# The reciprocal of the key norms, taken with time on the partitions

### What is the reference?

```
r, zw, k, v, za, zg = split(z)                      # z = shifted rms_norm(x) @ w_in
w_log = -softplus(-(w0 + tanh(zw) @ w2)) - 0.5
a = sigmoid(a0 + za @ a2)
kk = k * k_k                                         # 8 heads of 64 features
kk = kk / maximum(sqrt(sum(kk * kk, over the 64 features of a head)), 1e-12)
k = k * (1 + (a - 1) * k_a)
```

### Which lines change?

Before, a product with a 128x128 block of ones per head sums the squares over a head and spreads the sum to all of its features; ScalarE takes the root of 128x1024, VectorE the maximum and the reciprocal of 128x1024. After, eight products with the squares as the stationary side and a 128x2 head indicator as the moving side give the sums with time on the partitions, 16 numbers a partition. Root, maximum and reciprocal are of 128x16. ScalarE copies the inverse out to 128x1024 (each number 64 times), eight transposes turn it back into PSUM, between the halves of the next keys' block (or at once, in the last pair), and VectorE multiplies the keys by it from PSUM. The second low-rank product, which writes the same PSUM tile, waits for that multiplication and not for the root.

```diff
             def first_gates(p):
                 act.wait_ge(norms_kk, p + 1)
-                act.activation(root, ps_a[:, :], ACT.Sqrt).then_inc(rooted_kk, 1)
+                act.activation(norm_by_time[:, :, :].rearrange("p t e -> p (t e)"), ps_a[:, 0:2 * TILES], ACT.Sqrt).then_inc(rooted_kk, 1)
                 act.wait_ge(low_rank, 3 * p + 1)
                 act.activation(rate, ps_w[:, :], ACT.Sigmoid, bias=pars[p % 2][:, W0:W0 + 1]).then_inc(gates, 1)
+                act.wait_ge(inverse_kk, p + 1)
+                spread = inverse_by_time[:, :, :].rearrange("p t e -> p (t e)").rearrange("p (k o) -> p k o", o=1).broadcast_to([P, 2 * TILES, N])
+                act.activation(wide.rearrange("p (k c) -> p k c", c=N), spread, ACT.Copy).then_inc(widened_kk, 1)
...
-            def multiply(j):
+            def multiply(j, between=None):
                 if j >= BLKS:
+                    if between:
+                        between()
                     return
...
                     for b in range(KB):
                         last = part(j, b, c)
+                    if between and c == cut[0]:
+                        between()
...
-                by_half(ps_a, same_head[:, :], sq).then_inc(norms_kk, 1)
+                for t in range(TILES):
+                    last = pe.matmul(ps_a[:, 2 * t:2 * t + 2], sq[:, t * P:(t + 1) * P], head_of[:, :], start=True, stop=True)
+                last.then_inc(norms_kk, 1)
                 by_half(ps_w, w2a2s[p % 2][0:N, :], wa[0:N, :]).then_inc(low_rank, 1)
-                multiply(j + 3)
-                pe.wait_ge(rooted_kk, p + 1)
+                def spread_inverse():
+                    pe.wait_ge(widened_kk, p + 1)
+                    for t in range(TILES):
+                        last = pe.transpose(ps_a[:, t * P:(t + 1) * P], wide[:, t * P:(t + 1) * P], kept.ident[:, :])
+                    last.then_inc(spread_kk, 1)
+
+                multiply(j + 3, spread_inverse)
+                pe.wait_ge(kk_scaled, p + 1)
                 by_half(ps_a, w2a2s[p % 2][N:P, :], wa[N:P, :]).then_inc(low_rank, 1)
...
+                dve.wait_ge(rooted_kk, p + 1)
+                link(dve.tensor_scalar(norm_by_time[:, :, :], norm_by_time[:, :, :], 1e-12, None, ALU.max))
+                dve.reciprocal(inverse_by_time[:, :, :], norm_by_time[:, :, :]).then_inc(inverse_kk, 1)
                 shift_r(p)
-                dve.wait_ge(rooted_kk, p + 1)
-                link(dve.tensor_scalar(root, root, 1e-12, None, ALU.max))
-                link(dve.reciprocal(root, root))
                 dve.wait_ge(gates, 2 * p + 1)
                 dve.tensor_tensor_scan(csum, keep, rate, 0.0, ALU.mult, ALU.add).then_inc(rates, 1)
                 dve.wait_ge(rates, 2 * p + 1)
                 dve.tensor_tensor(before, csum, rate, ALU.subtract).then_inc(rates, 1)
-                link(dve.tensor_tensor(kk, kk, root, ALU.mult))
+                dve.wait_ge(spread_kk, p + 1)
+                dve.tensor_tensor(kk, kk, ps_a[:, :], ALU.mult).then_inc(kk_scaled, 1)
+                dve.wait_ge(kk_scaled, p + 1)
```

More of the change, by code:

```diff
@@ L212, in project @@
         squares = [work[:, 4 * n:4 * n + 4, :].rearrange("p w (h c) -> p (w h) c", h=NH) for n in range(2)]
-        diff, e_neg, e_before, root, mix = before, rate, before, sq, sq
+        diff, e_neg, e_before, wide, mix = before, rate, before, sq, sq
         zki = csum
@@ L224, in project @@
         norm_root, gain = [kept.mask[:, c] for c in cut], ctx.sb("gain", [P, KB], F32)
-        same_head = ctx.sb("same_head", [P, P], F32)
         pars, w2a2s, g2s = [[ctx.sb(f"{n}{e}", shape, F32) for e in range(2)] for n, shape in (("pair_parameters", [P, 8]), ("w2a2_pair", [P, P]), ("g2_pair", [P, P]))]
         one_less_ka, mu_wg, idx_ln = ctx.sb("one_less_k_a", [P, 1], F32), ctx.sb("mu_wg", [P, 2], F32), ctx.sb("index_ln", [P, 2], F32)
+        norm_by_time, inverse_by_time, head_of = ctx.sb("norm_by_time", [P, TILES, 2], F32), ctx.sb("inverse_norm_by_time", [P, TILES, 2], F32), ctx.sb("head_of_feature", [P, 2], F32)
         st6, mv, sd, rs = ctx.sb("ki_stats", [P, TILES, 6], F32), ctx.sb("ki_mean_var", [P, TILES, 2], F32), ctx.sb("ki_std", [P, TILES], F32), ctx.sb("ki_rstd", [P, TILES], F32)
@@ L243, in project @@
         h_lo_rest = S("h_lo_by_vector_ready")
+        head_cleared = S("head_of_feature_cleared")
         mixed_wg, acted_wg = S("wa_and_g_mixed"), S("wa_and_g_acted")
-        kk_ready, squares_kk, norms_kk, rooted_kk, low_rank, gates, rates, exped = [S(n) for n in ("kk_ready", "kk_squared", "kk_summed", "kk_rooted", "low_rank", "gates", "rates_summed", "exped")]
+        kk_ready, squares_kk, norms_kk, rooted_kk, inverse_kk, widened_kk, spread_kk, kk_scaled, low_rank, gates, rates, exped = [S(n) for n in ("kk_ready", "kk_squared", "kk_summed", "kk_rooted", "kk_inverted", "kk_inverse_widened", "kk_inverse_spread", "kk_normed", "low_rank", "gates", "rates_summed", "exped")]
         r_mixed, v_shifted, v_mixed, gate_copied, factors, stored = [S(n) for n in ("r_mixed", "v_shifted", "v_mixed", "gate_copied", "factors_done", "factors_stored")]
@@ L277, in _ @@
             load_w(2)
-            for dst, src in ((same_head, io["table"][:, CB:CB + P]), (kept.ident, io["table"][:, CI:CI + P]), (mu_wg, io["mu_wg"]), (idx_ln, io["idx_ln"])):
+            for dst, src in ((kept.ident, io["table"][:, CI:CI + P]), (mu_wg, io["mu_wg"]), (idx_ln, io["idx_ln"])):
                 sp.dma_start(dst[:, :], src).then_inc(consts_loaded, 16)
@@ L297, in _ @@
                         load_parameters(p + 2)
-            sp.wait_ge(consts_loaded, 16 * 4)
+            sp.wait_ge(consts_loaded, 16 * 3)
             sp.wait_ge(stored, PAIRS * STORED)
@@ L562, in _ @@
             pe.wait_ge(copied, 2)
-            pe.wait_ge(consts_loaded, 16 * 4)
+            pe.wait_ge(consts_loaded, 16 * 3)
             pe.wait_ge(bias_copied, HEADS)
@@ L630, in _ @@
             dve.memset(kept.eps[:, :], NORM_EPS)
+            dve.memset(head_of[:, :], 0.0).then_inc(head_cleared, 1)
+            dve.wait_ge(head_cleared, 1)
+            for e in range(2):
+                dve.memset(head_of[e * N:(e + 1) * N, e:e + 1], 1.0)
             dve.memset(kept.ones[:, :], 1.0).then_inc(consts_set, 1)
@@ L662, in _ @@
             link(dve.tensor_tensor(before, zv[:, 0:SEQ], zv[:, 1:], ALU.subtract))
-            dve.wait_ge(consts_loaded, 16 * 4)
+            dve.wait_ge(consts_loaded, 16 * 3)
             dve.scalar_tensor_tensor(wa, before, mu_wg[:, 0:1], zv[:, 1:], ALU.mult, ALU.add).then_inc(mixed_wg, 1)
```

### What did one profiled run look like?

One profiled execution on the slowest core, in us unless ns is written; L12 is line 12 of the kernel. 1 busy time (PEld: TensorE's weight loads), 2 busy tenths in 40 slices (PEclk: granted clock), 3 DMA queues, 4 the chain that ended last, 5 costly groups with the idle time before them and its releaser, 6 DMA issues. The chain is left out here.

```text
span 841.8 us, 18331 instructions; the slowest of 8 cores (830.0 to 841.8 us)
## 1 busy us (share of the span) xinstructions
PE 722.7 (86%) x8080; PEld 540.0 (64%) x8080; DVE 478.9 (57%) x727; ACT 301.6 (36%) x482; POOL 176.0 (21%) x114
## 2 busy tenths in 40 slices
PE   3796899988950799999999999999989875998955
PEld 0254777665620379679867887778967634876844
DVE  2643359896695667676732333233243148798883
ACT  2323054343650122322233233233231127675752
POOL 1717134162191000000000000000000003344440
PEclk9558999998985889999999999999997987999977
DMA  8202912514204810021130301010092419898900
GB/s 260 67 13 88 134 61 57 161 40 138 76 25 109 268 53 3 27 48 56 33 96 2 102 3 52 2 52 2 3 326 78 136 67 317 298 329 311 345 4 25
DMA packets 40574, 89.79 MB, mean 107 GB/s; under 512 B 3952, under 2 KB 23824, under 8 KB 35248
## 3 DMA queue, kind: packets, MB, share of 16 engines
q1 hardware_dynamic: 40496, 88.63, 34.9%
HBM read 78.13 MB, written 10.49 MB: 105 GB/s over the span
## 5 line engine op out<-in xcount | busy, mean ns | idle before, releaser
L1416 DVE COPY_PREDICATED inverse_and_transpose<-shape_table_but_identity,ps_level 128x512 f32<-128x512 uint32 (+1 forms) x80 | 53.9, 674 | 142.0 <-PE ps_level L999 120.1
L1278 ACT ACTIVATE level_product<-ps_level 128x256 f32<-128x256 f32 (+1 forms) x80 | 29.0, 363 | 192.7 <-PE ps_level L975 141.2
L1126 PE MATMUL acc_after_side_steps<-x_then_h,w_attention 128*128 128x512 f32 x128 | 66.7, 650 | 25.2 <-DMA w_attention<-w_attn 25.2
L1343 POOL TENSOR_TENSOR state<-state_before_decay,chunk_decays 128x128 f32<-128x128 f32 x32 | 13.8, 432 | 318.5 <-DVE state_before_decay L1435 318.5
L129 PE MATMUL acc<-h_hi,w_hi 128*128 128x512 f32 x160 | 67.8, 424 | 13.8 <-POOL h_lo L459 9.8
L1131 PE MATMUL acc_after_side_steps<-w_attention,x_then_h 128*128 128x128 f32 x512 | 65.4, 281 | 0.0
L131 PE MATMUL acc<-h_lo,w_hi 128*128 128x512 f32 x160 | 65.0, 406 | 0.0
L130 PE MATMUL acc<-h_hi,w_lo 128*128 128x512 f32 x160 | 64.9, 406 | 0.0
L1131 PEld LDWEIGHTS acc_after_side_steps<-w_attention,x_then_h 128*128 128x128 f32 x512 | 59.6, 191 | 2.0
L1690 DVE TENSOR_TENSOR w_lo<-x_then_h,w_hi 128x2048 fp32r<-128x2048 f32 x15 | 49.2, 3310 | 7.7 <-ACT w_hi L1571 7.7
L1126 PEld LDWEIGHTS acc_after_side_steps<-x_then_h,w_attention 128*128 128x128 f32 x128 | 23.4, 201 | 47.0 <-issue 45.2
(11 more groups left out here) (288 smaller groups left out, 1593.5 us busy)
## 6 DMA issues: line engine op xcount, KB each, us to landing
x_then_h<-w_units SPq DMA_DIRECT2D x24, 1024.0 KB, 7.5
w_raw<-w_in SPq DMA_DIRECT2D x19, 512.0 KB, 5.0
w_attention<-w_units SPq DMA_DIRECT2D x9, 1024.0 KB, 8.6
rwkv_factors<-bias_then_factors SPq DMA_DIRECT2D x16, 512.0 KB, 6.8
factors<-rwkv_factors SPq DMA_DIRECT2D x32, 256.0 KB, 4.9
keys<-w_units SPq DMA_DIRECT2D x8, 1024.0 KB, 8.8
w_attention<-w_attn SPq DMA_DIRECT2D x12, 512.0 KB, 7.5
x_then_h<-xT SPq DMA_DIRECT2D x16, 256.0 KB, 8.3
```

Of the source, the lines that this page charges most:

```text
L1126: last = pe.matmul(ps_side[:, 0, :], rows, kept.h[:, b, cut[x]], start=(b == 0), stop=(b == KB - 1))
L1416: dve.copy_predicated(tt[h][s % 2][:, x, :, :], region(l + 1, x), ps_l[h][:, x, :, :]).then_inc(level_added[h], 1)
```

### What were the times without the change?

| | |
|---|---|
| time, median of 3 | 845.05 us (843.46 to 846.25) |
| profiled execution, its own time | 843.12 us |
| its span (slowest core) | 841.8 us; the eight cores 830.0 to 841.8 us |
| PE busy | 722.7 us (86%) |
| DVE busy | 478.9 us (57%) |
| ACT busy | 301.6 us (36%) |
| POOL busy | 176.0 us (21%) |
| granted TensorE clock, core 7 | 0.911 of full speed |

### What was predicted before the run?

TensorE's projection matmuls were taken to set the pace where the change acts. From 845.05 us, 2 us less wait, 1 us from smaller sums and 0 for the last pair gave 842.0 us, range 838.0 to 846.5.

### Faster or slower?

The edit cost 0.84% of the run time.

The changed kernel is slower: 851.2 us (median of 5 runs, 848.94 to 854.0) against 845.05 us; the ratio is 1.0084, with a 95% interval of 1.005 to 1.0117. Its profiled execution took 849.9 us with a span of 848.2 us (core 5, the slowest; the eight cores 838.7 to 848.2 us). DVE is busy for 442.4 us in place of 478.9 us. So the vector time that the change aimed at is gone, and the kernel still lost 6 us. The ratios and mean spans of this document leave out slow executions, in which the cores of one die ran longer at a lower clock (none of the changed kernel's five is one).

The account below looks back on a forecast made before the run.

Parts of the forecast that it names:

- That little of the saved vector time lies on the path in pairs 0 to 2: VectorE, pairs 0 to 2: most of the 6.55 us of reciprocal saved per pair turns into waiting for the second gate.
- Less overlap with GpSimd, so that TensorE waits less for pair 2's squares: Pair 1's vector chain: GpSimd's value mixing overlaps less of it, so TensorE's 6.05 us wait shrinks by 2 us (0 to 4).
- 1 us from smaller sums: TensorE, pair 2: the sums behind the wait, 3.75 us before, get smaller and save 1 us.
- Net there: 0: TensorE: eight turns a pair add 1.04 us, 4.2 us in all; two-column products in place of 512-column ones give back about as much.
- 0 gained, by my estimate, within 3 us: Last pair: the mix starts some 5 us earlier, but the delayed exponentials and contention use that up; 0 gained, within 3 us.
- the strongest way to the other side: Last pair: delayed gate, relus and GpSimd weighting push the last factors 5 us past their present end; slower by over 0.3%: 0.14.
- The rival sum: Whole kernel, last pair 5 us later: about 847 us with the 3 us gained elsewhere, 850 without; slower by over 0.3%: 0.14.

### Why was the prediction wrong?

The forecast was 842.0 us, with a range of 838.0 to 846.5 us; the kernel took 851.2 us. Two causes together make the loss. The main one is TensorE's clock: behind the eight sum products with a moving side of two columns the granted clock fell from 1.00 to 0.50 (from 2.4 to 1.2 GHz), and the matmuls behind them then ran at half speed for some microseconds. With 128 columns streamed in these products (126 of them zeros) and nothing else changed, the mean span over all cores fell from 844.0 to 837.1 us and the ratio to the kernel before went from 1.0084 to 0.9971. The second is the order in the last pair, which made the stretch from its sums to the second stage 47.0 us long in place of 41.8 us; with that pair done as before the mean span fell to 838.8 us, and with both edits to 831.8 us, 0.9911 of the kernel before.

Point by point:

- **That little of the saved vector time lies on the path in pairs 0 to 2** was right. The prediction reasoned that the mix (VectorE's operation that uses the second gate, `a`) cannot start before that gate, which stands behind the next projection block. After the change the mix waits 7.18 and 7.19 us for it in pairs 1 and 2 on core 5, and the saved 6.55 us turned into waiting.
- **Less overlap with GpSimd, so that TensorE waits less for pair 2's squares** was right in its mechanism, and too small. The prediction gave 2 us less wait (0 to 4). The wait went from 6.05 to 1.29 us, 4.8 us less and outside those bounds. From the start of the mix to the end of the chain pair 1 needs 11.9 us in place of 16.2 us: GpSimd's value mixing now ends before the gate comes, the split of weights behind it ends before the next multiplication starts, and that one takes 1.22 us in place of 3.30 us; a second operation that ran beside a split before takes 1.29 us in place of 3.24 us. The Trainium skill (GPSIMD Engine Reference, 8. Key points) says that the two engines share memory interfaces and collide when a VectorE instruction has two operands in SBUF; the rows agree: in the kernel before, the same multiplication of two 128x1024 operands took 2.91 us beside GpSimd in pair 1 and 1.22 us alone in pair 2.
- **1 us from smaller sums** behind that wait came out for another reason. They took 3.75 us at a granted clock of 0.50, to which it had fallen during the 6.05 us wait; at the full clock they took 1.95 us before and 1.92 us after. What was gained is the clock that the shorter wait left up, and not the size of the products.
- **"Net there: 0"**, the TensorE term of pairs 0 to 2, is the first step that failed. It let the small products give back what the eight turns (transposes) of a pair cost. They gave nothing back: 1.92 us for two columns against 1.95 us before, and 2.02 us even with 128 columns, in 16 stationary loads either way, so here it is not the columns that set their price. The turns cost their full 1.03 us: in the first stretch, from pair 0's sums to pair 1's, the kernel with 128 columns streamed is 1.0 us longer than the kernel before (32.3 against 31.4 us). And the prediction had no term for the clock behind products that stream next to nothing. That cost 2.9, 3.0 and 1.5 us in the three stretches between the pairs' sums, 7.4 us in all (changed kernel against the one with 128 columns streamed). Without it the three stretches are together 4.1 us shorter than before (96.4 against 100.4 us), with the turns already paid for. By the Trainium skill (TensorE: Matmul & The Clock Gate, Part 1) the gate goes by how busy the engine has been; in the profile TensorE is busy without a gap from the start of the sums on, for 1.92 us of sums with two columns and 2.02 us with 128, and the clock fell behind the first and not behind the second, so the busy time of the profile does not tell the two apart.
- **"0 gained, by my estimate, within 3 us"**, the last pair, is the second step that failed: it cost 5.2 us. The prediction had named this delay, with 5 us, as the strongest way to the other side, but took it for unlikely. It put the start of GpSimd's weighting about 6 us later; as a mean over the cores it began 9.1 us behind the last sums before and 22.0 us after the change, about 13 us later. It put the mix 5 us earlier; it came 3.0 us earlier (18.1 us behind the sums in place of 21.1 us), since it now waited for the second gate, which came 16.8 us behind the sums in place of 5.3 us. The index products, their relus and the exponentials stand behind that gate, and on core 5 VectorE's last factors waited 6.99 us for the exponentials. TensorE's own wait of 5.09 us for the scaled keys went with a low clock as well, and the second low-rank product took 3.78 us in place of 1.98 us. With all the new work kept, but the last turns written to another tile behind the gate products, so that the gate no longer waits for the scaled keys, the stretch is 41.3 us. So the order is the cause there and not the added work.
- **The rival sum, 847 us with the gains elsewhere and 850 us without them**: the measured 851.2 us lies near the latter. Its 5 us for the last pair were right; that the gains elsewhere did not show is the clock's doing, for which it had no term, so its closeness is in part luck.

By the stretches: 4.1 us saved, 7.4 us lost to the clock and 5.2 us to the last pair's order put the second stage 8.4 us later (with rounding and a start that is 0.1 us earlier). The compared times show 6.2 us of it for the slowest core and 5.6 us for the mean span. Where the remaining 2 to 3 us went is not settled; behind that point the cores of one execution differ by up to 10.6 us.

### What carries over to other kernels?

A small reduction moved onto TensorE's stationary side cost the same here with 2 columns as with 128 (1.92 and 2.02 us), so count its stationary loads. A burst with next to nothing to stream can halve the clock of the dense matmuls behind it; zero columns beside the real ones cost 0.1 us a burst here and kept it up. When an operation is made cheaper by a longer route through other engines, follow each buffer that the route occupies: here the turned values sat in the PSUM tile that the next gate needed, which cost no wait where a projection block ran meanwhile and cost 5 us in the one pair that had no block to hide it. A last round that lacks the filler of the others needs a sum of its own.

### What did the runs show of the hardware?

- The granted clock fell to 0.50 within a stretch in which TensorE was never idle: behind eight sum products of two streamed columns (16 matmul records in 1.92 us), after a wait of 1.3 us that did no harm before. Four matmuls of 64x512 then took up to 3.78 us in place of 1.98 us. It fell at all 24 such bursts (pairs 0 to 2, eight cores). With 128 columns in the same products it fell at one of 24, behind a wait of 2.0 us.
- Before the change the clock fell to 0.50 during the wait of 6 us ahead of pair 2's sums, on all eight cores, and the four products of 512 columns behind it took 3.75 us in place of 1.95 us.
- Eight fp32 products with 128x128 stationary sides show as 16 pairs of load and matmul, while eight turns by the identity show as 8: 1.92 us against 1.03 us.
